# An eight-core two-layer backbone with its first stage reordered: token tiles, modulation loads, and the folding of the sample

### Which function is being tuned?

```python
def _modulation(cond, w, b):                  # w: 1024 x 6144
    m = jax.nn.silu(cond) @ w + b
    return jnp.split(m[:, None, :], 6, axis=-1)

def _fourier_mix(h, w_out):                   # 4 groups of 256 channels
    hg = h.astype(jnp.float32).reshape(b, s, N_FOURIER_GROUPS, FOURIER_GROUP)
    f = jnp.fft.fft2(hg, axes=(1, 3)).real    # over tokens and over channels
    return f.reshape(b, s, d).astype(h.dtype) @ w_out

# layer 0: Fourier mixer; layer 1: attention (dense for the prompt,
# a neighbourhood window and a cache for the sample)
for i in range(DEPTH):
    sh_mp, sc_mp, gt_mp, sh_fp, sc_fp, gt_fp = _modulation(c_ctx[None, :], ada_w[i], ada_b[i])
    sh_ms, sc_ms, gt_ms, sh_fs, sc_fs, gt_fs = _modulation(c, ada_w[i], ada_b[i])
    hp = _rmsnorm(xp, g[0]) * (1.0 + sc_mp) + sh_mp
    hs = _rmsnorm(xs, g[0]) * (1.0 + sc_ms) + sh_ms
    mp, ms = mixer(hp), mixer(hs)
    xp = xp + gt_mp * _rmsnorm(mp, g[1])
    xs = xs + gt_ms * _rmsnorm(ms, g[1])
    fp = _rmsnorm(xp, g[2]) * (1.0 + sc_fp) + sh_fp
    fs = _rmsnorm(xs, g[2]) * (1.0 + sc_fs) + sh_fs
    xp = xp + gt_fp * _rmsnorm(_swiglu(fp, w_gate[i], w_up[i], w_down[i]), g[3])
    xs = xs + gt_fs * _rmsnorm(_swiglu(fs, w_gate[i], w_up[i], w_down[i]), g[3])
```

### Which lines change?

Eight staging tiles in place of six, the last two in space that `rst` and `tn` use later, and all eight prompt tiles loaded in one go behind the small tables. Two modulation weights (the fifth and sixth) get a ring of their own, `wm`. TensorE multiplies four modulation tiles ahead of the prompt's transform and one after each of its four sequences (before: one after each of eight half-sequences). `prep_s` starts with the prompt's channel stage and advances at every second step. During the sample's transform and channel stage a modulation tile is multiplied at every third step, the norm runs in steps 12 to 24 and from 34 on, and its rest runs under the sample's projection.

```diff
-                ["stage_%d" % i for i in range(6)] + ["bm_%d" % i for i in range(4)] + \
+                ["stage_%d" % i for i in range(8)] + ["wm_%d" % i for i in range(2)] + ["bm_%d" % i for i in range(4)] + \
@@ buffers
-        CA = {"p": sb("CA_p", O_ACT + 16384, (16, 256)), "s": sb("CA_s", O_ACT + 24576, (16, 256))}
+        CA = {"p": sb("CA_p", O_B + 8192, (16, 256)), "s": sb("CA_s", O_ACT + 24576, (16, 256))}
-        stage = ring("stage", [sb("stage%d" % i, O_SA + 4096 * i, (1024,), F32) for i in range(6)])
+        stage = ring("stage", [sb("stage%d" % i, O_SA + 4096 * i, (1024,), F32) for i in range(6)] +
+                     [sb("stage6", O_RS, (1024,), F32), sb("stage7", O_TN, (1024,), F32)])
+        wm = ring("wm", [sb("wm%d" % i, O_B + 4096 * i, (2, 8, 128)) for i in range(2)])
@@ steps
+        def sparse(gen, k):
+            for _ in gen:
+                for _ in range(k):
+                    yield
         def start_steps(ml0, np0):
             count = [0]
             def step():
-                if count[0] % 2 == 0:
+                c = count[0]
+                if c % 3 == 0:
                     next(ml0, None)
-                if count[0] >= 12:
+                if 12 <= c <= 24 or c >= 34:
                     next(np0, None)
                 count[0] += 1
             return step
+        def ring_of(n0):
+            return wm if n0 in ((0, 0, MODJ[4]), (0, 0, MODJ[5])) else w8
@@ mods and load8 take ring_of(n0) in place of w8
@@ dft_p, on TensorE and VectorE: step() once for each seq
-                        step()
+                    step()
@@ TensorE
             m00 = mods(0, 0)
+            for _ in range(4):
+                next(m00, None)
             dft_p(lambda: next(m00, None))
             channel("p", lambda: None)
             project("p.f", fT["p"], fourier_waits("p"), lambda: None)
             ml0 = chain(m00, mods(0, 1))
             np0 = norm("p.0")
-            dft_s(start_steps(ml0, np0))
+            step = start_steps(ml0, np0)
+            dft_s(step)
+            channel("s", step)
             for _ in ml0:
                 pass
-            channel("s", lambda: next(np0, None))
+            project("s.f", fT["s"], fourier_waits("s"), lambda: next(np0, None))
             for _ in np0:
                 pass
-            project("s.f", fT["s"], fourier_waits("s"), lambda: None)
@@ ScalarE
             def prep_s():
-                act.wait_ge(*MM.of(("ch", "p", 1, 7)))
...
-            channel("p", lambda: None)
-            ps = prep_s()
+            ps = sparse(prep_s(), 2)
+            channel("p", lambda: next(ps, None))
             project("p.f", lambda: next(ps, None))
             for _ in ps:
                 pass
+            act.wait_ge(*XU.of((3, 1, 1)))
             np0 = norm("p.0")
-            dft_s(start_steps(iter(()), np0))
-            channel("s", lambda: next(np0, None))
+            step = start_steps(iter(()), np0)
+            dft_s(step)
+            channel("s", step)
+            project("s.f", lambda: next(np0, None))
             for _ in np0:
                 pass
-            project("s.f", lambda: None)
@@ VectorE
-            prep_p()
             m00 = mods(0, 0)
+            for half in range(2):
+                for _ in range(2):
+                    next(m00, None)
+                prep_p(half)
             dft_p(lambda: next(m00, None))
             channel_tables("p")
-            channel("p", lambda: None)
-            ps = prep_s()
+            ps = sparse(prep_s(), 2)
+            channel("p", lambda: next(ps, None))
             project("p.f", lambda: next(ps, None))
...
-            dve.wait_ge(*L_XP.of("x"))
             np0 = norm("p.0")
-            dft_s(start_steps(ml0, np0))
+            step = start_steps(ml0, np0)
+            dft_s(step)
+            channel_tables("s")
+            channel("s", step)
             for _ in ml0:
                 pass
-            channel_tables("s")
-            channel("s", lambda: next(np0, None))
+            project("s.f", lambda: next(np0, None))
             for _ in np0:
                 pass
-            project("s.f", lambda: None)
-            dve.wait_ge(*L_XO.of("x"))
-            dve.wait_ge(*L_XH.of("x"))
@@ VectorE's norm waits for Xp, or for Xso and Xsh, at its first tail
@@ SyncE
-            for tc in range(6):
-                load_tok(("p", tc), xtok_in["p"][:, tc * 1024:(tc + 1) * 1024])
             sp.dma_start(out=adaB, in_=adaB_in.rearrange("p (a b) -> p a b", a=2)).then_inc(*L_B.up("adaB", 16))
             sp.dma_start(out=gT, in_=gT_in.rearrange("p (a b) -> p a b", a=8)).then_inc(*L_G.up("gT", 16))
-            for tc in range(6, 8):
+            for tc in range(8):
                 load_tok(("p", tc), xtok_in["p"][:, tc * 1024:(tc + 1) * 1024])
```

More of the change, by code:

```diff
@@ L330, in mods @@
                     n = ("mod",) + n0
-                    wt = w8.take(n)
+                    r = ring_of(n0)
+                    wt = r.take(n)
                     b = open_in(sc, n)
@@ L334, in mods @@
                         pe.wait_ge(*SCT.of("scT"))
-                    pe.wait_ge(*landed(w8, "w8", n))
+                    pe.wait_ge(*landed(r, "wm" if r is wm else "w8", n))
                     for a in range(2):
@@ L340, in mods @@
                     m.then_inc(*MM.up(n))
-                    w8.ended(n, MM, n)
+                    r.ended(n, MM, n)
                     yield
@@ L1183, in tail @@
                     if c == 0:
+                        if prev == "p.f":
+                            dve.wait_ge(*L_XP.of("x"))
+                        elif prev == "s.f":
+                            dve.wait_ge(*L_XO.of("x"))
+                            dve.wait_ge(*L_XH.of("x"))
                         dve.wait_ge(*RSTD.of(x))
@@ L1272, in ffn_down, with prep_p @@
                         step()
-            def prep_p():
-                for tc in range(8):
+            def prep_p(half):
+                for tc in range(4 * half, 4 * half + 4):
                     if tc % 4 == 0:
@@ L1558, in load8 @@
             def load8(name, src):
-                ev = w8.before(name)
+                r, pre = (wm, "wm") if name[0] == "mod" and ring_of(name[1:]) is wm else (w8, "w8")
+                ev = r.before(name)
                 if ev:
                     pool.wait_ge(*ev)
-                pool.dma_start(out=w8.tile(name), in_=src.rearrange("p (a b c) -> p a b c", a=2, b=8)).then_inc(
-                    *sig["w8_%d" % w8.number(name)].up(name, 16))
+                pool.dma_start(out=r.tile(name), in_=src.rearrange("p (a b c) -> p a b c", a=2, b=8)).then_inc(
+                    *sig["%s_%d" % (pre, r.number(name))].up(name, 16))
             def mods(l, part):
```

### Where does the old version spend its time?

One profiled execution on the slowest core, in us unless ns is written; L12 is line 12 of the kernel. 1 busy time (PEld: TensorE's weight loads), 2 busy tenths in 40 slices (PEclk: granted clock), 3 DMA queues, 4 the chain that ended last, 5 costly groups with the idle time before them and its releaser, 6 DMA issues.

```text
span 1532.0 us, 21973 instructions; the slowest of 8 cores (1514.7 to 1532.0 us)
## 1 busy us (share of the span) xinstructions
PE 1282.3 (84%) x7325; PEld 617.5 (40%) x7450; DVE 513.2 (34%) x962; ACT 576.0 (38%) x1077; POOL 129.4 (8%) x249
## 2 busy tenths in 40 slices
PE   0685979964579998999987788997989999999884
PEld 0432435432234444555543344462434444434331
DVE  0557581711111006421054223081444342117102
ACT  2366356620011126511256554583434313342111
POOL 0100100011100000010100000002111000001100
PEclk9897779987789999999999999998999999999997
DMA  9938873466664353553554443446455344458963
GB/s 201 172 95 249 138 169 56 70 103 112 128 127 78 57 105 54 93 98 74 95 126 92 95 99 68 69 71 106 82 103 95 72 74 79 72 93 160 196 115 92
DMA packets 49115, 162.05 MB, mean 106 GB/s; under 512 B 5969, under 2 KB 12145, under 8 KB 48626
## 3 DMA queue, kind: packets, MB, share of 16 engines
q0 software_dynamic: 34752, 124.17, 47.6%
q1 hardware_dynamic: 14258, 36.48, 7.4%
HBM read 270.11 MB, written 14.68 MB: 186 GB/s over the span
## 4 chain that ended last, share of the span: by engine, by line
PE 64%; DMA 17%; issue 7%; ACT 6%; DVE 5%; POOL 0%; ACTq 0%; DVEq 0%; SPq 0%; POOLq 0%
PE ps L391 29%; PE ps L429 14%; DMA w<-guW 7%; PE ps L455 4%; PE ps L551 3%; DMA wd<-dW 3%; DMA w<-adaW 2%; DMA stage<-xtok_p 2%; PE ps L568 2%; PE ps L492 2%; ACT pT_p L1045 2%; DVE tn L1191 1%; DMA kT_p<-stg 1%; DMA stage<-xtok_s 1%; PE ps L523 1%
## 5 line engine op out<-in xcount | busy, mean ns | idle before, releaser
L391 PE MATMUL ps<-hT_p,w 128*128 128x512 bf16 x1364 | 333.1, 394 | 38.3 <-DMA w<-guW 33.3
L391 PEld LDWEIGHTS ps<-hT_p,w 128*128 128x128 bf16 x1408 | 134.6, 100 | 205.1 <-issue 67.8
L391 PE MATMUL ps<-hT_s,w 128*128 128x512 bf16 (+1 forms) x1037 | 203.4, 352 | 11.4 <-DMA w<-guW 8.1
L886 ACT ACTIVATE sg<-ps 128x512 f32<-128x512 f32 (+1 forms) x110 | 61.5, 559 | 297.5 <-PE ps L391 291.8
L865 ACT ACTIVATE sq<-ps 128x512 bf16<-128x512 f32 x112 | 63.9, 570 | 259.2 <-PE ps L429 220.3
L429 PE MATMUL ps<-act_p,wd 128*128 128x512 bf16 x690 | 156.1, 379 | 0.8
L391 PEld LDWEIGHTS ps<-hT_s,w 128*128 128x128 bf16 x1056 | 103.7, 99 | 108.7 <-issue 19.3
L429 PE MATMUL ps<-act_s,wd 128*128 128x512 bf16 (+1 forms) x521 | 105.0, 358 | 11.4 <-DMA wd<-dW 11.0
L1253 DVE TENSOR_TENSOR act_s<-sg,ps 128x512 bf16<-128x512 f32 (+1 forms) x66 | 40.1, 608 | 197.2 <-PE ps L391 196.0
L429 PEld LDWEIGHTS ps<-act_p,wd 128*128 128x128 bf16 x704 | 68.9, 98 | 83.0
L1562 POOL DMA_DIRECT2D w<-guW x88 | 46.9, 538 | 403.0 <-PE ps L391 325.2
(11 more groups left out here) (153 smaller groups left out, 1563.9 us busy)
## 6 DMA issues: line engine op xcount, KB each, us to landing
w<-guW POOLq DMA_DIRECT2D x88, 512.0 KB, 7.3
w<-adaW POOLq DMA_DIRECT2D x48, 512.0 KB, 9.4
wd<-dW POOLq DMA_DIRECT2D x32, 704.0 KB, 6.8
stage<-xtok_s SPq DMA_DIRECT2D x16, 512.0 KB, 7.3
w<-qkW POOLq DMA_DIRECT2D x16, 512.0 KB, 5.8
bm<-BM POOLq DMA_DIRECT2D x16, 384.0 KB, 5.9
stage<-xtok_p SPq DMA_DIRECT2D x8, 512.0 KB, 14.2
w<-fwW POOLq DMA_DIRECT2D x8, 512.0 KB, 8.8
```

The source lines that it names most:

```text
L391: m = pe.matmul(b[:, 0:w], lhsT=wt[:, half, dc], rhs=hT_t[g, blk][:, dc], start=dc == 0, stop=dc == 7)
L886: act.activation(out=t, in_=psum.tile(n)[:, 0:w], func=AF.Silu).then_inc(*SG.up(n))
```

### How long did it take before?

| | before |
|---|---|
| time, median of 3 (lowest to highest) | 1528.21 us (1527.13 to 1530.55) |
| the profiled execution: time, span of its slowest core | 1533.34 us, 1532.0 us |
| spans of the eight cores | 1514.7 to 1532.0 us |
| PE, PEld, DVE, ACT, POOL busy | 84%, 40%, 34%, 38%, 8% of the span |
| the chain that ended last, by engine | PE 64%, DMA 17%, issue 7%, ACT 6%, DVE 5% |
| DMA | 162.05 MB, 106 GB/s in the mean |

### What was predicted before the run?

Up to about 150 us the kernel was taken as bound by transfers and the order in which they can start. Gains of 17 + 8 + 8 less 3 made 30 us, so 1498 us was predicted, between 1484 and 1514.

### Did it help?

The kernel now needs 0.84% more time.

The changed kernel is slower: 1540.65 us in the median of four runs (1539.1 to 1541.98), against 1527.67 us in the median of four (1524.89 to 1530.55) for the kernel before. The ratio is 1.0084, with a 95% interval of 1.0062 to 1.0107, so about 13 us more, where 30 us less were forecast. Some executions of any kernel here fall into a slower state of the chip, in which the cores of a die show a lower clock: the medians in this document count every execution unless they say otherwise, while the ratios leave the slow ones out and so are not the quotient of two medians.

What follows compares the result with a forecast made beforehand.

Steps and rivals of the forecast that it cites:

- The channel stage was to start 17 us earlier: Prompt's channel stage, at 74.59 us before: about 17 us earlier, through weights and token tiles that no longer wait for buffers.
- 13.69 us of it from a wait for the fifth modulation weight: Before the prompt's channel stage: TensorE's 13.69 us wait for that weight goes, with six weights there from the start.
- 8 us were to come from filling a 20 us gap of the DMA engines with folding: 80 to 100 us: early folding and eight buffers fill the DMA gap; transfers, ScalarE and VectorE limit the gain to 8 us.
- 3 us were to go for slower evictions and the norm moved under the sample's projection: Channel stage and sample's projection: slower evictions and the moved norm cost about 3 us.
- 8 us were to come back from clock and waits in the sample's transform: Sample's transform: shorter idle time and a norm spread wider give back about 8 us of slow clock and waits.
- The way to a slower time: Sample tiles crowd out weights, folding delays evictions, clock stays low through both transforms: about 1535 us; chance of slower 0.05.

### Why was the prediction wrong?

The main cause of the slowdown is the folding of the sample's tokens, begun under the prompt's channel stage in steps of 10.3 us. Folding is what makes the inputs of the sample's transform; it goes by quarters of four token tiles, each of them eight VectorE operations of about 1.2 us, which the change runs as one step. VectorE also frees every PSUM bank of the channel stage, in program order, so TensorE stood for 9.57 and 10.29 us while a quarter was folded. With the folding alone put back behind the channel stage the kernel took 1524.54 us, a ratio of 0.9971 (0.9939 to 1.0003) to the kernel before in place of 1.0084; with the folding left early but cut into steps of one operation it took 1527.09 us, a ratio of 0.9972 (0.9941 to 1.0004). Each takes back the whole slowdown. The start, which was to bring the most, is a second cost, and the clock in the sample's transform a third, point by point (means are over the eight cores of one execution):

- **The channel stage was to start 17 us earlier, 13.69 us of it from a wait for the fifth modulation weight: wrong in size and, in sum, in sign.** It started 5.1 us later in the mean (77.0 us against 71.9). Two steps failed. First, 13.69 us was the length of a transfer on the chain, from 45.89 to 59.58 us, and not a wait of TensorE. Under most of it TensorE went on with the prompt's transform; it stood idle for 3.73 us:

```profile
53.90 2.09 PE L473 MATMUL ps<-dft,xn_p 128*128 128x256 bf16 x16
59.72 0.56 PE L338 MATMUL ps<-scT,w 128*128 128x2 bf16 x16 [3.73 <-DMA w<-adaW]
```

  On the eight cores this wait was 0.35 to 4.15 us. So from ScalarE taking up the last prompt tile to the channel stage's start the change saved 5.7 us (28.4 against 34.1 in the mean). The low clock behind the idle time is part of that: in the kernel before it had fallen to 0.50 from 60 to 65 us. Second, the last token tile came later: ScalarE took it up at 48.6 us in the mean in place of 37.7 (49.88 against 38.35 on the slowest cores). The prediction counted two more weights beside the tiles. It missed that multiplying four of them early frees their buffers early, so that two more modulation weights and two projection weights were asked for from 16.64 to 31.54 us. Six weights, 3 MB, went ahead of or beside the last tiles. With those six held until the last prompt tile was in, ScalarE took up that tile at 35.6 us, the channel stage started at 68.1 us, 3.8 us before that of the old kernel, and the time was 1532.0 us, a ratio of 1.0 (0.9962 to 1.0038). With the whole start put back it was 1.0036 (0.9992 to 1.008). The Trainium skill says in "DMA: Bandwidth & Descriptors", section "Queues, rings and completion order", that each DMA engine takes turns between the queues that have work for it. The traces fit this: beside the weights the changed kernel's last tiles came 4.3 to 4.9 us apart (ScalarE took them up at 40.69, 45.03 and 49.88 us), and with the weights held the last four came within about 6 us (between 29.50 and 35.73 us).
- **8 us were to come from filling a 20 us gap of the DMA engines with folding: none did.** The stretch from the channel stage to the sample's transform grew from 73.6 to 79.0 us. The DMA engines did work in the gap, but no transfer is on the changed kernel's chain in this stretch. With the folding begun only behind the channel stage the stretch was 68.3 us, 5.3 us under before, and with early folding in small steps 67.7 us, so the early beginning itself is worth 0.6 us at most. The 5.3 us most likely come from the two extra staging tiles: the chain of the kernel before waited three times for sample tiles, 5.9 us each, and that with the folding put back not once. The tiles were not changed alone. Early folding in coarse steps then cost 10.7 us of it.
- **3 us were to go for slower evictions and the norm moved under the sample's projection: mis-sized.** The evictions alone held TensorE for 19.9 us. The prediction did not ask in what piece the 10.3 us of a quarter's folding came and what stood behind it. The moved norm is unlikely to be a cost: on the two cores whose clock rose early, the stretch with that norm in it took 98.2 us, where the quickest core of before took 102.4, and with the old schedule put back the kernel was no faster.
- **8 us were to come back from clock and waits in the sample's transform: not realised.** The idle time before it did shrink, from 9.23 to 6.78 us on the slowest core, but the clock did not follow. On six of eight cores it stood at 0.50, the lower of its two levels, until about 200 us, and from the transform to the feed-forward they took 113 us; the two whose clock rose at about 160 us took 98.2. Before, that stretch took 106.8 us in the mean. The metric is the slowest core, so six or two make little difference. With the folding put back no core took more than 110.5 us, and the mean was 103.0 in place of 109.3, so about 6 of the 17 us between the two kernels (by their ratios) came this way, over and above the 10.7 us.
- **The way to a slower time was named in part** (sample tiles crowding out weights, folding in front of evictions, a low clock through both transforms, 1535 us) and given one chance in twenty. The folding in front of evictions is what ran. The crowding ran the other way round, weights delaying the prompt's tiles, and the clock was low in the sample's transform only; in the prompt's, from 55 to 70 us, it was granted in full (1.00) on the slowest core. That the 1535 us lie near the measured time is in part luck. The profile before spoke for the folding: VectorE was busy for 9.13 of the channel stage's 16.17 us, and a quarter of folding, four operations on tiles of 128x1024 and four more, was in its trace.

Open: why the clock rose on some cores and stayed low on others, with the same program and nearly the same start (154.9 to 157.8 us). With the step schedule put back no core was above 108.3 us in that stretch, but the kernel was no faster (ratio 1.0069, 1.0021 to 1.0118). No run here takes the clock apart from the folding and the start.

### What carries over to other kernels?

Work that is slid under another stage has to be cut to the size of that stage's slack on each engine, not only in sum: one 10.3 us step on the engine that frees PSUM banks held TensorE for 9.57 us once the four banks were full, while the same eight operations, one behind each eviction, held it for 4.5 us. A transfer's length on the chain is not what its removal returns: look how long the engine that needs it stood idle (13.69 us of transfer, 3.73 us of idle time here). Consuming a buffer earlier also refills it earlier, so before moving a product ahead, follow the ring on to what is then loaded next, and what it takes its bandwidth from. A long gap in the DMA row is a gain only if the transfers behind it are what the path waits for.

### What did the runs show of the hardware?

TensorE can stay at the lower clock while it is busy almost without a break. From 160 to 200 us the slowest core was busy for 39.73 of 40 us at a granted clock of 0.50, and the same program on another core had 0.99 at that time. One stretch of core 2 and then of core 4, of the same execution (the columns are the stretch and its length, then PE, PEld, DVE, ACT and POOL busy with instructions, the granted clock, the DMA share and GB/s):

```profile
170.00:190.00 20.00, 20.00 (x99) 6.59 (x98) 6.09 (x17) 5.92 (x10) 1.58 (x3) 0.50 0.53 93
```

```profile
170.00:190.00 20.00, 18.18 (x141) 8.00 (x140) 15.72 (x34) 11.19 (x19) 2.64 (x5) 1.00 0.81 142
```

In the same 20 us the second core issued 141 matmuls in place of 99. From the sample's transform to the feed-forward the difference between such cores is 14.8 us (113.0 against 98.2), more than the whole measured change.

Two small tables ahead of the token tiles were followed by a late first tile: ScalarE took it up at 16.49 us in the changed kernel, at 14.84 with the later weights held, and at 8.37 and 6.50 in the two kernels that load the tables behind six tiles, the one before and the one with the start put back. These are single cores of one execution each, and the order of the tables was not changed alone.
